# A hybrid convolution and attention layer on eight cores: repacked weights, casts by three engines, a re-planned order, x and y moved by GpSimd

## The edit

Five things. The weights are packed on the host into one array wa in which each chunk is 128 rows of 8 KB, so a load is one plain copy. The casts are dealt out by a table: of the first 64, 32 go to VectorE, 16 to ScalarE and 16 to GpSimd; of the 18 wide ones 9, 5 and 4. All six first chunks are issued by ScalarE ahead of everything, chunks 6 to 24 by SyncE. Loads of x from tile 4 on and all stores of y are issued by GpSimd (the first four x by SyncE). And the plan is made anew: the kinds of projection come in the order q, k, v, h, c, a, b, z in its tables, with other offsets, durations and dependencies, and the planner now has a model of three DMA rings that share the transfers. Before its loop ScalarE runs one small Square. The load of `small` follows the first x; GpSimd waits for it only where it reads it.

```diff
+CAST_BY = [("DVE", "ACT", "DVE", "POOL")[i % 4] if i < 64 else ("ACT", "DVE", "POOL", "DVE")[i % 4] for i in range(NW)]
-KINDS = ("q", "k", "v", "a", "h", "c", "b", "z")
+KINDS = ("q", "k", "v", "h", "c", "a", "b", "z")
-PERIOD = 26.0
+PERIOD = 25.79
...
+THEN = {"q": -2.49, "k": 10.06, "h": 5.08, "c": 7.39, "v": 10.53, "a": 16.83, "b": 18.82, "z": 20.29, "S": 12.77, "st": 36.05, "wo": 52.11, "g": 68.4}
...
-                   ("POOL", "rx hist rr rm gx rf pT gf ck cv"), ("SP", "x Tx TP Ty Tm ystore ko vo co vn")):
+                   ("POOL", "x ystore rx hist rr rm gx rf pT gf ck cv"), ("SP", "Tx TP Ty Tm ko vo co vn")):
...
-        b = 94.0 + 30.0 * min(n - GROUP, 2) + PERIOD * max(n - GROUP - 2, 0)
-        t = {k: b + PERIOD / 8 * i for i, k in enumerate(KINDS)}
-        score, apart, stat, wo, g = b + 11.3, PERIOD / 4, b + 32.0, b + 53.5, b + 70.0
+        b = SECOND + RAMP * min(n - GROUP, 2) + PERIOD * max(n - GROUP - 2, 0)
+        early = LAST.get(n, (0.0, 0.0, 0.0))
+        t = {k: b - early[0] + THEN[k] for k in KINDS}
...
-        due["V", n, j] = score + apart * j + 8.7
+        due["V", n, j] = score + apart * j + AFTER_S
...
-    begin = [("x", 0, 0), ("L", 0, 0), ("x", 1, 0), ("L", 1, 0), ("x", 2, 0), ("L", 2, 0), ("x", 3, 0), ("L", 3, 0), ("rel", 0, 0), ("L", 4, 0), ("L", 5, 0)]
+    begin = [("x", 0, 0), ("x", 1, 0), ("x", 2, 0), ("x", 3, 0), ("rel", 0, 0)]
...
-    for c in range(6, NCHUNK):
-        work["L", c, 0] = ("ACT", 0.5, [("L", c - 1, 0)] + [("W", i, 0) for i in range(NW) if CHUNK_OF[i] == tenant(c)], arrival(c) - 9.0, 0.0)
+    for c in range(NCHUNK):
+        work["L", c, 0] = (LOADER if c >= 6 else "ACT", 0.45, [("W", i, 0) for i in range(NW) if CHUNK_OF[i] == tenant(c)], c - 40.0, 0.0)
...
         def load(E, c):
...
-            E.e.dma_start(out=place_of(c).rearrange("p (d c) -> p d c", c=width),
-                          in_=source[128 * d:128 * d + 128 * count, c0:c0 + width].rearrange("(d p) c -> p d c", p=128)).then_inc(s_wst[PLACE[c]], 16)
+            E.e.dma_start(out=place_of(c), in_=wa[128 * c:128 * c + 128, :]).then_inc(s_wst[PLACE[c]], 16)
...
+            ACT.wait_ge(s_cst, 1)
+            S_.activation(out=gt[:, 0, 0:1], in_=cst[:, 0:1], func=AF.Square)
             for what, n, j in ACT_ORDER:
...
+            def store_y(n):
+                POOL.wait_ge(s_fin, n + 1)
+                G_.dma_start(out=ya_[128 * n:128 * n + 128, :], in_=xr[:, n % XS, :]).then_inc(s_out[n % XS], 16)
...
+            def cast(i):
+                dst, gain, d = weights[i]
+                POOL.wait_ge(*landing(i))
...
+                G_.tensor_scalar(out=dst, in0=stage(i), scalar1=g[:, d:d + 1], scalar2=None, op0=ALU.mult).then_inc(s_wpool, 1)
...
+                elif what == "x":
+                    load_x(POOL, n)
+                elif what == "ystore":
+                    store_y(n)
...
+    chunks = [rows(f(w_in)[0])[d:d + 4, :, COL[k]:COL[k] + 512] for k in KINDS for d in (0, 4)]
+    chunks += [rows(f(w)[0])[d:d + 2] for w in (w_out, w_ple_proj, w_ple_gate) for d in range(0, f(w).shape[1] // 128, 2)]
+    wa = np.concatenate([c.transpose(1, 0, 2).reshape(128, 2048) for c in chunks])
```

More of the change, by code:

```diff
@@ L218, in make_plan, with length, landed @@
             ready[engine].append(u)
+    rings, coming, left, clock = {"SP": [], "ACT": [], "POOL": []}, [], {}, 0.0
+    def length(u):
+        t, f = work[u][1], FIXED.get(u[0])
+        if f is not None and u[1] < GROUP:
+            t = f + (t - f) * (u[1] + 1) / 5
+        if u[0] == "TP" or work[u][0] != "PE":
+            return t
+        return t * next((more for until, more in SLOW if free["PE"] < until), 1.0)
+    def landed(u, t):
+        end[u] = t
+        for f in followers.get(u, ()):
+            count[f] -= 1
+            if not count[f]:
+                ready[work[f][0]].append(f)
@@ new lines, in transfers @@
+    def transfers(until):
+        nonlocal clock
+        busy = [r for r in rings.values() if r]
+        t = min([coming[0][0]] if coming else [], default=1e9)
+        if busy:
+            t = min(t, clock + len(busy) * min(left[r[0]] for r in busy))
+        if t > until or t == 1e9:
+            return False
+        for r in busy:
+            left[r[0]] -= (t - clock) / len(busy)
+        clock = max(clock, t)
+        for r in busy:
+            if left[r[0]] < 1e-6:
+                u = r.pop(0)
+                landed(u, t + AFTER + (1.4 if u[0] == "pT" else 0.0))
+        while coming and coming[0][0] <= t:
+            _, u = coming.pop(0)
+            left[u] = TRANSFER[u[0]] * (min(u[1] + 1, 5) / 5 if u[0] == "TP" else 1.0)
+            rings[work[u][0]].append(u)
+        return True
@@ L234, in at @@
                 return None
[L235 removed]
+            t = max(t, end[r] + LAG)
         return t
[L238 removed]
+    while sum(map(len, orders.values())) < len(work):
         best = None
@@ L250, in make_plan @@
         start[u] = t
-        free[engine] = t + work[u][1]
-        end[u] = free[engine] + LANDING.get(u[0], 0.0) + (TP_LATE if u[0] == "TP" and u[1] < GROUP else 0.0)
+        free[engine] = t + length(u)
+        if u[0] in TRANSFER:
+            coming.append((t + min(BEFORE, work[u][1]), u))
+            coming.sort()
+        else:
+            landed(u, free[engine])
         if u[0] in ("P", "st", "wo", "g", "p"):
@@ L256, in make_plan @@
             uses.append((u[1], u[0]))
-        for f in followers.get(u, ()):
-            count[f] -= 1
-            if not count[f]:
-                ready[work[f][0]].append(f)
+    while transfers(1e8):
+        pass
     return orders, start, end, turns, uses
```

184 lines of the change are left out of this document (99 added, 85 removed), and 8 rows, old and new, of the table LENGTH.

## The computation

```python
def prompt_layer(x, p, ...):
    xn = rmsnorm(x, norm_in)
    h, bg, cg, zc, q, k, v, za = project_in(xn, w_in)     # one 1024 x 4096 projection, 8 kinds of 512
    u = cg * h
    yc = bg * short_conv(u_ext, conv_w, S) * jax.nn.silu(zc)   # 3 causal taps
    ya = band_attention(qc, k_band, v_band, rel, valid, rel_bias).reshape(B, S, D_ATT)
    ya = ya * jax.nn.silu(za)                              # 8 heads of 64, own chunk of 64 + 8 before
    x = x + merge_out(yc, ya, norm_conv, norm_att, w_out)  # rmsnorm of each half, then w_out
    x = per_layer_embed(x, p, ple_norm, w_ple_gate, w_ple_proj)  # x + sigmoid(rms(x) @ W_g) * (p @ W_p)
y = rmsnorm(x, final_norm)
```

## Where the time went without the edit

| | us |
|---|---|
| median of 3 runs (lowest, highest) | 1063.27 (1059.32, 1063.99) |
| the profiled execution | 1057.13 |
| its span on the slowest core, 5 | 1056.1 |
| spans of the 8 cores | 1044.9 to 1056.1 |
| TensorE, VectorE, ScalarE, GpSimd busy | 914.2, 652.7, 588.8, 230.2 |
| moved by DMA | 134.64 MB, 127 GB/s mean |

### One profiled run, no edit

How to read it: one execution, slowest core, us unless ns; L and a number is a source line. 1 busy time by engine, 2 the same in 40 slices (tenths; PEclk the granted TensorE clock), 3 DMA queues, 4 the chain that set the end, 5 groups by cost and what they waited for, 6 DMA issues and landing times.

```text
span 1056.1 us, 31909 instructions; the slowest of 8 cores (1044.9 to 1056.1 us)
## 1 busy us (share of the span) xinstructions
PE 914.2 (87%) x11880; PEld 638.4 (60%) x11880; DVE 652.7 (62%) x1265; ACT 588.8 (56%) x1174; POOL 230.2 (22%) x411
## 2 busy tenths in 40 slices
PE   2685779899889998999999899999998999999663
PEld 2543665566556666666666666666676766667431
DVE  2446675577646666776677666766665776677441
ACT  4365454665546556666666566555565666655232
POOL 1001013322302222222222222221221222222132
PEclk9786789999989999999999999999998999999777
DMA  8789863555785675666667666756655666556751
GB/s 263 253 232 207 221 145 81 105 132 119 107 148 114 117 119 104 116 114 113 115 113 124 93 105 113 118 110 108 114 109 109 111 135 127 112 103 109 131 81 51
DMA packets 279401, 134.64 MB, mean 127 GB/s; under 512 B 253264, under 2 KB 257744, under 8 KB 279248
## 3 DMA queue, kind: packets, MB, share of 16 engines
q1 hardware_dynamic: 265616, 106.31, 52.4%
q10 hardware_dynamic: 7728, 19.92, 6.4%
q0 software_dynamic: 5904, 6.36, 4.6%
HBM read 57.61 MB, written 19.94 MB: 73 GB/s over the span
## 4 chain that ended last, share of the span: by engine, by line
PE 53%; DMA 19%; SPq 7%; DVE 7%; issue 6%; ACT 6%; POOL 1%; ACTq 0%; DVEq 0%; POOLq 0%
PE bk L508 24%; DMA PT<-Pe 10%; PE bk L602 10%; SPq L1093 5%; PE bk L592 4%; PE bk L589 4%; DMA late<-late 4%; DMA VC<-w_in 3%; PE bk L503 3%; PE bk L612 2%; PE pv L569 2%; ACT late L730 2%; DVE xr L920 2%; ACT Pe L724 2%; PE scores L539 2%
## 5 line engine op out<-in xcount | busy, mean ns | idle before, releaser
L508 PE MATMUL bk<-xsT,Win 128*128 128x128 bf16 x6336 | 401.7, 225 | 26.4 <-DVE ca L872 10.2
L508 PEld LDWEIGHTS bk<-xsT,Win 128*128 128x128 bf16 x6336 | 381.8, 101 | 49.8 <-issue 32.5
L724 ACT ACTIVATE Pe<-scores,nm 128x640 bf16<-128x640 f32 (+5 forms) x264 | 198.6, 755 | 89.8 <-DVE nm L888 81.8
L888 DVE TENSOR_REDUCE nm<-scores 128x1 f32<-128x640 f32 (+5 forms) x264 | 195.5, 775 | 71.9 <-PE scores L546 68.2
L602 PE MATMUL bk<-Wg,late 128*128 128x512 bf16 x528 | 131.8, 395 | 19.1 <-DMA late<-late 18.8
L503 PE MATMUL bk<-Win,xsT 128*128 128x512 bf16 x528 | 128.1, 388 | 2.2 <-ACT Win L647 2.2
L1027 POOL TENSOR_TENSOR xr<-xr,gt 128x512 f32<-128x512 f32 x66 | 84.0, 1272 | 76.0 <-DVE gt L932 75.0
L569 PE MATMUL pv<-V,PT 128*128 128x64 bf16 x1200 | 57.1, 195 | 44.9 <-DMA PT<-Pe 44.9
L994 POOL TENSOR_TENSOR st<-st,cst 128x1 f32<-128x1 f32 x99 | 20.9, 211 | 337.3 <-ACT late L730 189.4
L602 PEld LDWEIGHTS bk<-Wg,late 128*128 128x128 bf16 x528 | 48.9, 101 | 74.9 <-issue 29.2
L569 PEld LDWEIGHTS pv<-V,PT 128*128 128x128 bf16 x1200 | 48.1, 99 | 57.7 <-issue 50.0
(11 more groups left out here) (117 smaller groups left out, 1037.6 us busy)
## 6 DMA issues: line engine op xcount, KB each, us to landing
xr<-xa SPq DMA_DIRECT2D x33, 512.0 KB, 3.6
ya<-xr SPq DMA_DIRECT2D x33, 512.0 KB, 2.7
PT<-Pe SPq DMA_TRANSPOSE x264, 2.9
Wout<-w_in ACTq DMA_DIRECT2D x4, 1024.0 KB, 11.5
Wg<-w_in ACTq DMA_DIRECT2D x4, 1024.0 KB, 9.7
pT<-pa POOLq DMA_DIRECT2D x33, 64.0 KB, 3.2
Wout<-w_in SPq DMA_DIRECT2D x2, 1024.0 KB, 12.5
Wg<-w_in SPq DMA_DIRECT2D x2, 1024.0 KB, 26.4
```

Of the source, the lines that this page charges most:

```text
L508: i = T_.matmul(bank[:, 128 * j:128 * j + 128], lhsT=Win[:, d, f:f + 128], rhs=X[:, d, :], start=(d == 0), stop=(d == 7), skip_group_check ...
L724: S_.activation(out=Pe[:, j % 2, e, lo:hi], in_=scores_ps[:, e, lo:hi], func=AF.Exp, bias=nm[:, n % 2, h:h + 1], accum_out=su[:, n % 2, h: ...
L888: V_.tensor_reduce(out=nm[:, n % 2, h:h + 1], in_=scores_ps[:, e, keys_from(n):keys_to(n)], axis=mybir.AxisListType.X, op=ALU.max, negate= ...
```

## Forecast, written ahead of the run

TensorE was taken to bound the middle (floor 26.6 us per tile), something keeping work from it the start. 1057.1 - 26 - 18 - 4 + 1 = 1010.1, and with the runs' median 6.2 higher, 1016 us; its own range 998 to 1035.

## On the chip

New time over old: 0.966, so faster.

The changed kernel takes 1025.2 us (median of 4 runs, 1024.4 to 1028.2) against 1061.6 us for the kernel before in the runs beside it: ratio 0.966, 95% interval 0.963 to 0.970. That is 36 us less; forecast were 47 less (1016 us). The profiled execution took 1025.5 us with a span of 1023.6 on its slowest core, core 6.

A forecast was written before the change was run, and what follows sets the result against it.

The forecast's parts named there:

- The middle, -26: Tiles 9 to 32: the new order gives all three TensorE waits room; 80% of 32.5 us won, at most -32.5.
- x and y on GpSimd, 0: Moving loads of x and stores of y to GpSimd's queue ends SyncE's waits and costs 0.
- 5 us of cover: GpSimd's queue, each tile: the load of x is gone about 5 us before it matters; beyond that, maxima are delayed.
- transposes stay late: Rival: DMA engines set PT's latency, so nothing is won in the middle or between; 1046 us, chance 0.11.
- The start, -18: First 140 us: earlier weight loads and casts taken off ScalarE put TensorE about 17 us ahead; -32.5 to +10.
- longer runs: Weight loads at the start: 8 KB runs instead of 2 KB taken as 0, with 9 us left to the bounds.
- third caster: Start: GpSimd takes 20 casts, 33 us of its time, and ScalarE goes from 41 casts to 21.
- meetings with VectorE's casts: Start: 20 GpSimd casts slow VectorE's by 9 us or a little more, 33 by the lock rule; hidden in idle time.
- Between, -4: 160 to 324.1 us, tiles 4 to 8: a quarter of TensorE's 16.3 us of waits won, 0 to -10.
- the end, +1: Last store through GpSimd adds 1 us (0 to 3); the last 87 us otherwise change by 0 (-6 to +4).
- What would show it: Measurable signs for right or wrong: tile time, PT and gate waits, SyncE's queue, last weight load, TensorE's busy time and clock.
- signs for wrong: VectorE's scaling waits over 1 us a tile, PT's wait only moves pairs, or DMA under 0.85 busy before the last load.

The follow-up runs named there:

- run 10: The kernel before with only the new plan, first six weight loads on ScalarE ahead of everything, small Square and later load of `small`: 1007.6 us, ratio 0.950.
- run 1: The changed kernel with the loads of x and the stores of y back in SyncE's queue: 1003.1 us, ratio 0.939.
- run 4: The changed kernel with GpSimd's load of x (tiles 10 to 30) held until tile n-5's hidden-state transpose has landed: 1028.7 us, ratio 0.968.
- run 3: The changed kernel with loads of x of tiles 10 to 30 moving 64 KB instead of 512 KB, timed only: 1006.1 us, ratio 0.946.

## Review

### Why the prediction was right, and where it was not

**The sign and the range** held: faster, 1025 us in 998 to 1035. The sum came out 9 us too low by the median. One term, put at 0, was 17 to 18 us, and that it did not show more is luck: the order, left without the new queue, won more than its term.

**The middle, -26.** The reading of the waits was right. Given alone, the order removes all three: the loss of the middle falls by 35 us (50.9 to 15.6), or by 29 us by the tile times and the 81 more loads in them. Either is about the whole of the 32.5 that the earlier trace rows lists. The forecast tile of 27.1 us or less is there in run 10 (26.8), but on no core of the changed kernel, where the term gave 7 to 14.

**x and y on GpSimd, 0.** This is the step that failed. The prediction asked only whether GpSimd's queue would stand, and found 5 us of cover, which held: VectorE waits for the branches' root 18.8 us from 330 to 930 in the changed kernel and 20.0 with x and y on SyncE, so that is no difference between them. (Before the change it was 0.6; the wait came with the new order.) It did not ask what the transfers would meet. What it put at 0 measured 17 to 18 us in the new order and 32 to 36 in the old, because a transpose beside a load of x lands later when x is on GpSimd's queue. In the old order SyncE's queue had also kept the two apart in part: on the eight cores 176 transposes of PT ran beside x from 330 to 930 us, and 357 with x on GpSimd. In the new order x meets the hidden state's transpose as often on either queue (144 and 149 times); there it is the landing that grows, from 3.69 to 5.43 us. The waits of 3.2 and 2.6 us a tile, which the change was to remove, had cost TensorE nothing that a run shows.

The rival "transposes stay late" was the nearest to what happened, and the prediction argued against it with a misread row: the 2.6 us behind the issue of the second transpose count from the end of the issuing instruction. From its start, as the earlier trace rows counts, that transpose took 3.7 us to land. It was also taken from the kernel in which x was still on SyncE's queue; a landing time read in one arrangement of queues is no bound for another.

**The start, -18.** Right in size, wrong in cause. 17.3 us were won, and the DMA engines were 0.99 busy where they had been 0.86; the last weight load was issued at 126.7 us and not 142.3 (125 was forecast). But only 8 of the 17 us of unused DMA time were used: from 40 to 80 us the share stayed at 0.77 (0.78 before). And with all three means undone the start keeps 12 of the 17, with the last load at 139.2 us. The unused 17 us of the DMA engines and the 17 us of TensorE were the same number without being the same thing: what kept TensorE idle was mostly something in the old plan of the first tiles, or in the place of the first six loads. Which wait it was is not shown. The 0 taken for the longer runs was 4, inside its bound of 9. The third caster, priced as relief of ScalarE, is worth nothing or less; GpSimd's casts took 40 us per core where 33 were forecast, and what their meetings with VectorE's casts cost, put at 9 us or at most 33, was 3.

**Between, -4, and the end, +1:** 6.5 and 1.4, as they were. That the four cache loads "keep their place" was said and not priced: they cost some 9 us in the kernel of run 1, and the changed kernel waits 9.4 us for PT at the same place.

**What would show it:** TensorE's 48 us at over 0.8 came (52.8 at 0.89), SyncE no longer waits for the final multiply, the gate's wait is gone. PT's wait under 6 us (12.1), tiles of 27.1 us (27.9) and the last load by 125 us (126.7) did not come. Of the signs for wrong, none fired as written. PT's wait stayed mostly at the fourth pair; VectorE's scaling waited 0.9 us a tile for GpSimd, just under the 1 us named; and the DMA share was 0.89 from 40 us to the last load. A sign for longer landings was missing, and the landing of the hidden state's transpose, 4.1 us before and 5.4 after, would have been it.

### What to carry to other kernels

A queue that waits is not yet a queue that costs: before moving a transfer to a queue of its own, look at what it will then run beside, above all at transposes with a reader that is near. Undo the parts of a change one at a time and all together, since here one part of five (the order, with the first six loads ahead) won 5% alone and another (the queue) took 2.7% back. An edit that keeps one thing apart can hold back another: read the waits of every engine before calling a run a proof (run 4). And compare stretches by equal work, and by more than one measure where the orders differ.

### What the runs showed of the hardware

The landing time of a transpose depends on whose queue a big transfer next to it is on. All 8 cores, 330 to 930 us, from issue to landing, with the number of transposes in brackets; "beside x" means at least 0.7 us together in flight (worked out from the traces):

```
                               PT beside x            PT otherwise   hidden state beside x
                               mean         over 4 us     mean       mean
before                         3.31 (176)      24%        3.18       3.41 (2)
x on SyncE (run 1)             3.52 (247)      25%        3.14       3.69 (144)
x on GpSimd, after             3.91 (328)      43%        3.15       5.43 (149)
x on GpSimd, run 4             4.20 (313)      64%        3.20       5.25 (16)
x on GpSimd, old order         4.80 (357)      74%        3.25       4.73 (110)
```

It is the queue and not only which of the two is issued first: where x came after the hidden state's transpose, that transpose took 3.69 us with x on SyncE (all 144) and 5.72 with x on GpSimd (38 of the 149).

PT away from x takes nearly the same in all. The DMA engines' total time is the same too: the two large queues of the changed kernel from 300 to 930 us (packets, MB, share of 16 engines) and, after them, those of run 1:

```profile
q1 hardware_dynamic: 185704, 47.27, 49.1%
q0 software_dynamic: 9792, 25.10, 14.1%
```
```profile
q1 hardware_dynamic: 196733, 72.01, 61.5%
q0 software_dynamic: 3456, 1.57, 2.6%
```

63.2 and 64.1%. So the engines' work is nearly the same in sum; what changes is who waits. In these rows a packet of SyncE's queue is 255 bytes on average and one of GpSimd's 2560. The Trainium skill ("DMA: Bandwidth & Descriptors", section "Queues, rings and completion order") says that a DMA engine with work in several queues serves them in turn and drains a whole packet, several descriptors, from one before it switches. If the packets of these rows behave like that, a transpose gets a small part of each turn beside x. The table agrees with the direction, and run 3, with an eighth of x's bytes, as well (hidden state beside x 4.20 us). But whether a packet of the profile is a packet of that rule is not shown, and no run here changed the packet size alone, so why the queue matters stays open.

Also not expected: a cast of 128 x 512 took GpSimd 1569 to 1971 ns by groups, where the prediction had taken half of 2776; VectorE's takes 482.
